# Second attention of a hybrid diffusion layer: scores four steps ahead instead of three, masks behind the values step of their turn

## The diff under test

The second attention's `LOOK` becomes 4: a values step stands four scores steps behind, as in the first attention. And each mask entry is placed after the values step of its turn, not before it.

```diff
-LOOK = (4, 3)
+LOOK = (4, 4)
@@
         plan.append(("S", s))
-        if 0 < i and queue[i - 1].kind == "band":
-            plan.append(("mask", queue[i - 1]))
         if ended:
             plan.append(("div", ended.pop(0)))
         while done <= i - LOOK[queue[done].br]:
             values_step(queue[done])
             done += 1
+        if 0 < i and queue[i - 1].kind == "band":
+            plan.append(("mask", queue[i - 1]))
```

## The program it belongs to

```python
x = x + 0.5 * gt1 * swiglu(modulate(x, norm_ffn1, sh1, sc1), f1_gate, f1_up, f1_down)
y, aux = mixer(modulate(x, norm_mix, shm, scm))
x = x + gtm * y
x = x + 0.5 * gt2 * swiglu(modulate(x, norm_ffn2, sh2, sc2), f2_gate, f2_up, f2_down)
```

```python
band_logits = jnp.einsum('bnqkgd,bnjkd->bkgnqj', qb, k_band).astype(jnp.float32) * scale
band_logits = jnp.where(mask, band_logits, NEG_INF)
ctx_logits = jnp.einsum('bnqkgd,blkd->bkgnql', qb, ck).astype(jnp.float32) * scale
...
p = softmax_f32(jnp.concatenate([band_logits, ctx_logits, sink_col], axis=-1))
...
out = (jnp.einsum('bkgnqj,bnjkd->bnqkgd', p_band, v_band)
       + jnp.einsum('bkgnql,blkd->bnqkgd', p_ctx, cv))
```

## Baseline

| | us |
|---|---|
| three runs | 1872.36, 1963.67, 2166.94 |
| their median | 1963.67 |
| the profiled execution | 1876.25 |
| its span on the slowest core (core 3) | 1874.7 |
| spans of the 8 cores in it | 1868.6 to 1874.7 |

### Its profile

One profiled execution on the slowest core, in us unless ns is written; L12 is line 12 of the kernel. 1 busy time (PEld: TensorE's weight loads), 2 busy tenths in 40 slices (PEclk: granted clock), 3 DMA queues, 4 the chain that ended last, 5 costly groups with the idle time before them and its releaser, 6 DMA issues.

```text
span 1874.7 us, 30806 instructions; the slowest of 8 cores (1868.6 to 1874.7 us)
## 1 busy us (share of the span) xinstructions
PE 1790.0 (95%) x10123; PEld 813.9 (43%) x10123; DVE 1174.1 (63%) x1683; ACT 636.2 (34%) x937; POOL 259.1 (14%) x259
## 2 busy tenths in 40 slices
PE   1999999999999999999999999999999999999996
PEld 0444444444444344454434444444444444444442
DVE  1456666666667935677763444467766666666688
ACT  3461111111114656676893222254411111111144
POOL 2000000000003200226651000032100000000043
PEclk7999999999999999999999999999999999999998
DMA  9933423234112543542216111351031111111114
GB/s 200 237 58 68 74 51 60 54 57 79 35 35 85 142 100 74 89 103 66 69 46 124 24 28 35 76 127 45 1 68 34 33 25 23 23 34 35 34 46 180
DMA packets 22647, 130.27 MB, mean 69 GB/s; under 512 B 2656, under 2 KB 4448, under 8 KB 13024
## 3 DMA queue, kind: packets, MB, share of 16 engines
q0 software_dynamic: 14112, 83.02, 24.7%
q1 hardware_dynamic: 8384, 45.29, 6.6%
HBM read 178.67 MB, written 23.59 MB: 108 GB/s over the span
## 4 chain that ended last, share of the span: by engine, by line
PE 86%; DMA 4%; DVE 3%; issue 3%; ACT 2%; POOL 1%; DVEq 0%; ACTq 0%; POOLq 0%
PE ps L666 39%; PE ps L619 20%; PE ps L684 19%; PE ps L819 4%; PE ps L774 2%; DMA adas<-w_ada 2%; DMA bias<-bias 1%; DVE tmpn L1050 1%; PE ps L652 1%; DMA wslot<-f2w 1%; DVE xT L1044 1%; DVE xT L1073 1%; ACT hT L912 1%; PE ps L636 1%; PE ps L720 1%
## 5 line engine op out<-in xcount | busy, mean ns | idle before, releaser
L666 PE MATMUL ps<-hT,wslot 128*128 128x512 bf16 x3520 | 832.5, 380 | 4.4 <-ACT hT L912 4.3
L1073 DVE SCALAR_TENSOR_TENSOR xT<-ps,scal,xT 128x512 f32<-128x512 f32 x848 | 597.9, 744 | 199.6 <-PE ps L684 197.2
L666 PEld LDWEIGHTS ps<-hT,wslot 128*128 128x128 bf16 x3520 | 345.3, 98 | 424.8 <-issue 13.8
L684 PE MATMUL ps<-actb,wslot 128*128 128x512 bf16 x1760 | 454.4, 381 | 9.2 <-DVE xT L1073 4.3
L922 ACT ACTIVATE sgb<-ps 128x512 f32<-128x512 f32 x220 | 131.3, 597 | 809.1 <-PE ps L666 808.9
L684 PEld LDWEIGHTS ps<-actb,wslot 128*128 128x128 bf16 x1760 | 169.5, 98 | 221.2 <-issue 25.1
L1062 DVE TENSOR_TENSOR actb<-ps,sgb 128x512 bf16<-128x512 f32 x220 | 152.1, 691 | 164.3 <-PE ps L666 160.9
L619 PE MATMUL ps<-hT,w_g 128*128 128x512 bf16 x640 | 146.1, 382 | 0.0
L1161 DVE TENSOR_TENSOR tmpn<-ps,tmpn 128x512 f32<-128x512 f32 x80 | 55.3, 692 | 121.4 <-PE ps L619 121.4
L912 ACT ACTIVATE hT<-tmpn,scal 128x512 bf16<-128x512 f32 x120 | 82.1, 716 | 69.3 <-DVE tmpn L1050 52.1
L1050 DVE SCALAR_TENSOR_TENSOR tmpn<-xT,scal,rstd 128x512 f32<-128x512 f32 x120 | 94.3, 815 | 15.7 <-ACT rstd L904 14.2
(11 more groups left out here) (122 smaller groups left out, 1248.2 us busy)
## 6 DMA issues: line engine op xcount, KB each, us to landing
adas<-w_ada POOLq DMA_DIRECT2D x17, 1024.0 KB, 8.2
wslot<-f1w POOLq DMA_DIRECT2D x11, 1024.0 KB, 7.8
wslot<-f2w POOLq DMA_DIRECT2D x11, 1024.0 KB, 8.9
scrX<-xT SPq DMA_DIRECT2D x5, 2048.0 KB, 6.7
xT<-scrX SPq DMA_DIRECT2D x5, 2048.0 KB, 15.0
xT<-x_fm POOLq DMA_DIRECT2D x8, 1024.0 KB, 42.1
y_fm<-xT SPq DMA_DIRECT2D x8, 1024.0 KB, 4.0
csT<-c_cs SPq DMA_DIRECT2D x15, 512.0 KB, 3.3
```

The source lines that it names most:

```text
L666: mm = e.matmul(banks[u.b], wv[:, c, j * 128:(j + 1) * 128], hT[:, c, tsl(t)], start=(c == 0), stop=(c == 7))
L684: mm = e.matmul(banks[u.b], wdv[:, j, dc * 128:(dc + 1) * 128], act_in[:, j, :], start=(g1 == groups[0] and j == 0), stop=(g1 == g and j = ...
L1073: e.scalar_tensor_tensor(xT[:, HOME[t], dc, :], banks[u.b], scal[:, ph, 2, dc, kind(t):kind(t) + 1], xT[:, HOME[t], dc, :], ALU.mult, ALU. ...
```

## Timing with the edit

The edit hardly moved the run time (-0.37%).

| | before | after |
|---|---|---|
| median of nine runs, us | 1876.18 | 1869.17 |
| lowest | 1872.36 | 1868.14 |
| span of the profiled execution, us | 1874.7 | 1867.9 |
| second attention, first scores step to first merging matmul, mean of 8 cores, us | 129.35 | 124.07 |

The ratio is 0.9963, with a 95% interval of 0.9949 to 0.9977: faster by 6.9 us (4.3 to 9.6), and no change by the measure of 2%. A few executions of either kernel lie at 1963 to 2179 us; comparisons leave them out, and the 1963.67 us shown ahead of the change was one of them. The forecast was 1873.0 us, a gain of 3.2; the profiled spans differ by 6.8. So the sign and the place were right, and the forecast size was half of what came.

The account below looks back on a forecast made before the run. PE was taken as the bound, with 86% of the chain. Gains of 1.01 (unit starts with a filler), 0.83 (units without), 1.02 (entry) and 0.37 (end) sum to 3.2 us: 1876.25 - 3.2 = 1873.0 us, recorded range 1862 to 1966.

Parts of the forecast that it names:

- The bound, and DVE's order: Second attention: PE's idle time, 8.4 us, limits the gain; DVE's sequence of masks and values steps stays, except at the entry.
- Unit starts with a filler: The 15 units with one filler before their first values step: 2.56 us lost to late output copies, 1.01 us to be gained.
- The six small losses: Six unit starts with a filler where a mask delays the output copy: all 1.01 us of PE's loss would go.
- The three that were to keep 0.52: First unit of a head pair, three places: copy behind mask and filler's rotation, about 0.52 us lost at each, gain 0.
- Units without a filler and the end: Three units with only a scores step covering the copy, gain 0.83 us; last band step's wait for its mask, gain 0.37.
- The entry: Start of the second attention: a scores step ahead of the first two fillers lets ACT catch up, gain 1.02 us.
- The clock: PE's lower clock behind the 1.74 us wait, 977 to 984 us: left at zero, bounds 1.5 gain and 3.0 loss.
- The bubbles stay: First rival, chance 0.2: unit-start waits come from the single pair of output banks; only entry and end gain, 1.4 us.
- All of it goes: Second rival, chance 0.12: mask-held copies, the 0.52s and the clock's fall vanish, 3.2 + 1.56 + 1.5 = 6.3 us.
- Fillers wait for ACT: Third rival, chance 0.08: ACT lags in the second attention, fifteen fillers wait 0.6 us each, 9 us, giving 1882 us.

## Afterwards

### Why the prediction was right or wrong

**The bound, and DVE's order: right.** Most of the gain came out of PE's standing time, and DVE's queue is the same inside the stage. That the halves cost 7 and 13 us when made alone shows that this was the point of the change.

**Unit starts with a filler: 1.01 forecast, 1.55 measured.** The six small losses went as worked out (the copy starts 0.18 us behind the scores step). The three that were to keep 0.52 keep 0.46, 0.18 together. The remaining 0.36 are gaps of about 0.05 us ahead of the third band step's values, by the rows their wait for the mask, at many units; the walk through the timeline of fillers did not look at them.

**Units without a filler and the end: 1.20 forecast, 1.6 measured.** The first loss fell from 1.81 to 1.33 us, by 0.48, as worked out. The second wait, 1.61 us on core 3 before, had been shortened by PE's own lower clock ahead of it (1.79 on core 6, where the clock had not fallen yet); against that it gave 0.5 and not 0.35. The third stayed (1.58 and 1.59), as the forecast had it, and the rest, 0.6, is the end, forecast at 0.37.

**The entry: 1.02 forecast, 0.84 measured.** I took the whole of a loss whose bounds were 0 and 1.02. Putting each mask ahead of a values step that ends no unit took another 0.23 us there: what was left stood with DVE's order.

**The clock: the step that failed.** "I leave it as it is; the bounds are a gain of 1.5": the whole of that bound came on core 3, and 0.9 to 1.6 us by core, 1.3 in the mean, by the stage before against the one with PE kept busy. That run shows that PE's standing still was the cause; the first two waits were cut from 1.74 and 1.61 to 1.26 us. The second half, 1.46 us at the start of the merging on cores 3, 4 and 7, was not in the forecast at all. I had written that core 3 stays at 2.4 GHz after the next two waits. It does not: behind the third its matmuls of 993.15 and 993.26 take 0.37 and 0.48 us in place of 0.30, and the low clock runs on into the merging (0.89 above). I had read the clock only as far as the end of the stage. The sentence that the same fall stands behind this wait on the other cores is wrong for core 6, as said above. Of the 3.6 us by which the forecast fell short of the spans, the waits are 0.8, the clock inside the stage 1.5, the clock at core 3's merging 1.46, and the other parts of the kernel take 0.2 back.

**The rivals.** *The bubbles stay* (1874.9) did not come; the small ones went with the output banks as many as before, so there the bubbles were a matter of order and not of space; the three without a filler stay in the greater part, as it says. *All of it goes* (1870) came nearest, within 1 us, but partly by luck: one of its three terms did not happen, as 0.46 of each 0.52 stayed, and the fall at the merging is in none of them. *Fillers wait for ACT* did not come: no filler waits for an exponential, and ACT's one exponential more ahead of the logarithm cost nothing that shows. That ACT may be the next limit was seen only in the copy in two halves.

**My expectations of the runs** missed twice in the same way: 128 and 138 us for the two halves, where 135.1 or more and about 142 came. Both priced two masks at the 0.7 to 0.85 us of one that stands alone, and two beside POOL took 3.08 and 3.37. The halved copy missed (120.9, 123.1) since ACT was left out.

### What to carry to other kernels

Write the order out for each engine before and after an edit: a deeper look-ahead and the place of a mask were each a loss alone and a gain together, because only together do they leave DVE's queue as it is and move PE alone. When a wait of PE is priced, look at the granted clock behind it, up to the start of the next stage and on the slowest core: here 0.8 us less of waiting at two unit starts came with 0.9 to 1.6 us by the clock in the stage, and with another 1.5 behind it on three cores of eight. And price a short instruction of DVE by what it takes beside POOL, if POOL is busy there.

### What the runs showed of the hardware that was not expected

- In the kernel before, one wait of PE of 1.74 us, in a stretch where it was busy else, was followed by some 3.4 us at 1.2 GHz on seven cores of eight (0.76 of the full clock over 7 us, and 0.24 x 7 / 0.5 is 3.4), and on the eighth the same fall stood behind the next wait, of 1.79 us. It cost 0.9 to 1.6 us by core, near to the wait itself. Waits of 1.74 us and more in other runs brought a fall on six of eight, three of eight and one of eight cores (the last with one of 1.87 to 1.89 us). Waits of 1.26, 1.26 and 1.59 us were followed by none on 24 of 24 cores, in three profiled executions. What tells the cores apart was not found. Matmuls whose result nobody reads, put in the wait, kept the clock at 2.4 GHz and cost nothing that shows.
- The same mask of 128 x 1024 bf16 takes 0.69 us alone and up to 1.76 beside POOL in the kernel after, 1.95 with POOL kept busy on purpose.
